# Three-pass out products for the convolution half, beside the attention

## What was changed

Both native products become split ones with `by_pool`. Their input `cgate` is split ahead of them: ScalarE writes `cg_hi` in two halves among its sixteen transpose copies (after steps 8 and 11), VectorE writes `cg_lo` over the old `cgate`. `cg_hi` lies where the queries' token-major copy (`q_tok`) lay, so all query transposes now come ahead of the key transposes. GpSimd computes the low parts of the 16 units a layer, behind its two memsets.

```diff
--- before.py
+++ after.py
@@ -56,6 +56,7 @@
 PAD = 2 * GRID - 1
 HEADS_AHEAD = 4
 MLSTM_FIRST = 3
+CG_STEPS = (8, 11)
 MEAN_STEPS = (2, 8, 13)
 LAST_MEAN_STEP = 1
 VAR_STEP = 3
@@ -88,6 +89,7 @@
         self.col, self.ada = col, ada
         self.early, self.last_early, self.by_pool = early, last_early, by_pool
         self.u0 = self.b0 = 0
+        self.after_pool = False
 
     def unit(self, i, k, u):
 
@@ -159,6 +161,8 @@
         W1 = W0 + 32
         mixsrc = at("mixsrc", W1, [P, KT, T])
         gate, cgate = mixsrc[:, 0:CT, :], mixsrc[:, CT:KT, :]
+        cg_lo = at("cg_lo", W1 + 8, [P, CT, T], F32R)
+        cg_hi = at("cg_hi", 80, [P, CT, T], F32R)
         scr = at("scr", W1, [P, KT, T])
         x_tok = at("x_tok", W1, [P, TT, DM])
         sq12 = at("sq12", W1 + 16, [P, 3, 2, T])
@@ -337,6 +341,7 @@
             if prods:
                 g.u0 = prods[-1].u0 + prods[-1].blocks * len(prods[-1].units)
                 g.b0 = prods[-1].b0 + prods[-1].blocks
+                g.after_pool = prods[-1].by_pool
                 g.unsplit = prods[-1].unsplit + prods[-1].native * prods[-1].blocks * len(prods[-1].units)
             prods.append(g)
             return g
@@ -365,9 +370,9 @@
             G["pw", l] = product("pw", a["w_pw"][l], 4, CB, full[0:2], 4, "a", conv, None, plain(0),
                                  ada=(3 + 3 * l, 24, 1))
 
-            G["outca", l] = product("outca", a["w_out"][l, DC:2 * DC], 4, CB, full[0:2], 4, "a", cgate, None, plain(0),
+            G["outca", l] = product("outca", a["w_out"][l, DC:2 * DC], 4, CB, full[0:2], 4, "a", cg_hi, cg_lo, plain(0), by_pool=True,
                                     ada=(4 + 3 * l, 0, 2))
-            G["outcb", l] = product("outcb", a["w_out"][l, DC:2 * DC], 4, CB, full[0:2], 4, "a", cgate, None, plain(DM // 2),
+            G["outcb", l] = product("outcb", a["w_out"][l, DC:2 * DC], 4, CB, full[0:2], 4, "a", cg_hi, cg_lo, plain(DM // 2), by_pool=True,
                                     ada=(4 + 3 * l, 16, 2))
             G["outm", l] = product("outm", a["w_out"][l, 0:DC], 8, CB, full[0:2], 4, "a", m_hi, m_lo, plain(0), last_early=True)
         w2 = a["w_in_2"][0]
@@ -646,6 +651,8 @@
                 link(pool.memset(qrT[ROPE:P], 0.0))
                 pool.memset(krT[ROPE:P], 0.0).then_inc(rope_padded, 1)
                 pool.wait_ge(rope_padded, l + 1)
+                split_low(G["outca", l])
+                split_low(G["outcb", l])
                 if l + 1 < LAYERS:
                     pool.wait_ge(gap_summed, l + 1)
                     pool.memset(acc_of(GAP_MOD[l + 1] + 1)[:], 0.0).then_inc(ada_zeroed, 1)
@@ -940,10 +947,15 @@
                 qk_root(1)
                 ahead(act, G["pw", l], prep, none)
                 for b in range(16):
-                    dst = (qnT, knT, qrT, krT)[b // 4]
-                    c = PQ + 2 * l + b // 4
-                    tr_copy(QK_TR[l] + b, dst[0:(P, ROPE)[b // 8], 2 * (b % 4):2 * (b % 4) + 2, :],
-                            par[:, c:c + 1] if b < 8 else 1.0)
+                    x, rope = b // 8, b // 4 % 2
+                    dst = ((qnT, qrT), (knT, krT))[x][rope]
+                    c = PQ + 2 * l + x
+                    tr_copy(QK_TR[l] + b, dst[0:(P, ROPE)[rope], 2 * (b % 4):2 * (b % 4) + 2, :],
+                            1.0 if rope else par[:, c:c + 1])
+                    if b in CG_STEPS:
+                        wait_out(act, G["pw", l])
+                        j = 4 * CG_STEPS.index(b)
+                        split_hi(cgate[:, j:j + 4, :], cg_hi[:, j:j + 4, :])
                 attend = attention(l, logit, probT)
 
                 def attend_and_split(_, s, l=l, attend=attend):
@@ -1105,6 +1117,8 @@
                     if done is not None and u == min(len(g.units), PARTS) - 1 - before[0].last_early > 0:
                         done()
                     if not g.native and not g.by_pool:
+                        if g.after_pool and k == 0 and u == 0 and isinstance(i, int):
+                            dve.wait_ge(w_split, n - g.unsplit)
                         dve.wait_ge(w_hi_done, n + 1 - g.unsplit)
                         sz = nk * g.cols
                         dve.tensor_tensor(w_lo[:, fixed % PARTS, 0:sz], w_raw[:, fixed % RAW, 0:sz],
@@ -1392,6 +1406,8 @@
                     if k == 1:
                         q_root()
                 through(g, pw_out)
+                for j in (0, 4):
+                    split_lo(cgate[:, j:j + 4, :], cg_hi[:, j:j + 4, :], cg_lo[:, j:j + 4, :])
                 dve.wait_ge(mask_done, 1)
                 attend = attention(l, logit, lambda h: [(slice(t, t + 1), ss[:, 1, t * NH + h:t * NH + h + 1]) for t in range(TT)],
                                    lambda h: causal[:],
@@ -1791,14 +1807,14 @@
                 multiply(G["pw", l], ready=(un_ready, lambda t: CT * l + t))
                 wait_out(pe, G["q", l])
                 for b in range(16):
-                    if b in (4, 8):
-                        pe.wait_ge(qk_ready, 2 * l + b // 4)
+                    if b == 4:
+                        pe.wait_ge(qk_ready, 2 * l + 2)
                     dst = tr_bank(QK_TR[l] + b)
-                    c0, c1 = ((0, NOPE), (NOPE, QK))[b // 8]
+                    c0, c1 = ((0, NOPE), (NOPE, QK))[b // 4 % 2]
                     for j in range(2):
                         for t in range(TT):
                             last = pe.transpose(dst[0:c1 - c0, j * T + t * P:j * T + (t + 1) * P],
-                                                (q_tok, k_tok)[b // 4 % 2][:, t, 2 * (b % 4) + j, c0:c1], ident[:])
+                                                (q_tok, k_tok)[b // 8][:, t, 2 * (b % 4) + j, c0:c1], ident[:])
                     last.then_inc(tr_ready, 1)
                 pe.wait_ge(tr_read, QK_TR[l] + 16)
 
@@ -1814,10 +1830,10 @@
                 wait_out(pe, G["pw", l])
                 pe.wait_ge(rope_padded, l + 1)
                 attend = attention(l, scores, lambda h, kt: v_tok[:, kt, h * P:(h + 1) * P], logit, probT, skip=True)
-                multiply(G["outca", l], attend)
+                multiply(G["outca", l], attend, ready=(mix_ready, lambda t: 4 * l + t // 4))
                 reduce_mod(3 * l + 3)
                 multiply(G["outcb", l], lambda _, s: attend(_, s + HALF_STEPS))
-                multiply(G["outm", l], ready=(mix_ready, lambda t: 2 * l + t // 4))
+                multiply(G["outm", l], ready=(mix_ready, lambda t: 4 * l + 2 + t // 4))
 
             norm(2)
             multiply(G["qb"], ready=(h_ready, lambda t: KT * 2 + t), by_tile=True)
@@ -1904,7 +1920,7 @@
             pe.wait_ge(o_read, NH * 3)
             multiply(G["out2b"], mlstm)
             head_sum(NHA - 1)
-            multiply(G["out2a"], ready=(mix_ready, lambda t: 2 * LAYERS + t // 2))
+            multiply(G["out2a"], ready=(mix_ready, lambda t: 4 * LAYERS + t // 2))
             norm(3)
             multiply(G["upa"], ready=(h_ready, lambda t: KT * 3 + t), by_tile=True)
             reduce_mod(11)
```

## The program it belongs to

```python
for l in range(DEPTH):                        # DEPTH = 2
    mod = c_act @ ada_w[l] + ada_b[l]         # shift, scale, gate
    h = rms_norm(x, norm_g[l]) * (1.0 + scale) + shift
    z = h @ w_in[l]
    ...
    q = concatenate([q[..., :NOPE_DIM], apply_rope(q[..., NOPE_DIM:], cos, sin)], axis=-1)
    k = concatenate([k[..., :NOPE_DIM], apply_rope(k[..., NOPE_DIM:], cos, sin)], axis=-1)
    attn = causal_block_attention(q, k, v)    # 8 heads
    mla_out = attn * silu(mla_gate)
    u = silu(layer_norm(causal_depthwise_conv(u, dw_w[l], dw_b[l]), ...))
    conv_out = (u @ w_pw[l] + b_pw[l]) * silu(conv_gate)
    y = concatenate([mla_out, conv_out], axis=-1) @ w_out[l]   # 2048 x 2048
    x = x + gate * y
```

## Baseline

| what | value |
|---|---|
| median of 3 runs | 2317.61 us (2315.53 to 2318.05) |
| the profiled execution's own time | 2316.93 us |
| its span | 2315.1 us |
| PE busy | 2170.8 us, 94% |
| DVE busy | 1733.4 us, 75% |
| ACT busy | 953.9 us, 41% |
| POOL busy | 214.0 us, 9% |
| GpSimd's low part of one unit, `w_lo<-w_raw,w_hi` 128x1024 | 64 of them, mean 2516 ns |
| HBM read over the span | 555.57 MB, 241 GB/s |

### Profiler output for the unedited kernel

How to read it: one execution, slowest core, us unless ns; L and a number is a source line. 1 busy time by engine, 2 the same in 40 slices (tenths; PEclk the granted TensorE clock), 3 DMA queues, 4 the chain that set the end, 5 groups by cost and what they waited for, 6 DMA issues and landing times.

```text
span 2315.1 us, 39250 instructions
## 1 busy us (share of the span) xinstructions
PE 2170.8 (94%) x15305; PEld 2043.6 (88%) x15305; DVE 1733.4 (75%) x2349; ACT 953.9 (41%) x1480; POOL 214.0 (9%) x130
## 2 busy tenths in 40 slices
PE   2389999999999999999999999899999999999997
PEld 2389997889999978999999987799999999988886
DVE  6989997797899967878858857778785666554554
ACT  2145445235444343354354422255544444343443
POOL 0000580000008500051000000000000000000000
PEclk9599999999999999999999999999999999999999
DMA  9989956795997587879949975257876555565553
GB/s 330 353 279 348 306 164 230 266 326 174 346 349 240 148 312 232 292 187 323 327 133 349 363 258 162 82 191 255 274 251 179 183 182 181 181 218 185 188 193 125
DMA packets 390350, 559.32 MB, mean 242 GB/s; under 512 B 25543, under 2 KB 316943, under 8 KB 389724
## 3 DMA queue, kind: packets, MB, share of 16 engines
q1 hardware_dynamic: 386304, 550.70, 72.1%
q0 software_dynamic: 1456, 4.28, 0.8%
q10 hardware_dynamic: 2476, 2.82, 0.4%
HBM read 555.57 MB, written 2.18 MB: 241 GB/s over the span
## 4 chain that ended last, share of the span: by engine, by line
PE 81%; DVE 7%; DMA 5%; ACT 3%; issue 3%; SPq 0%; ACTq 0%; POOL 0%; DVEq 0%; POOLq 0%
PE gemm L1626 77%; DMA w_raw<-in_w_in 2%; DMA ada_first<-in_ada_w 2%; DVE w_lo L1110 1%; PE bankO L1703 1%; DVE ada_even L1078 1%; ACT w_hi L764 1%; PE stat L1648 1%; DVE ada_odd L1078 1%; DVE ada_acc L1097 0%; PE bankS L1809 0%; PE bankS L1810 0%; DVE scr L1150 0%; PE bankO L1899 0%; PE bankT L1714 0%
## 5 line engine op out<-in xcount | busy, mean ns | idle before, releaser
L1626 PE MATMUL gemm<-h_hi,w_hi 128*128 128x256 f32 (+1 forms) x3312 | 947.5, 286 | 24.1 <-DVE h_lo L1155 19.0
L1626 PE MATMUL gemm<-h_lo,w_hi 128*128 128x256 f32 (+1 forms) x3312 | 943.2, 285 | 0.0
L1626 PE MATMUL gemm<-h_hi,w_lo 128*128 128x256 f32 (+1 forms) x3312 | 943.0, 285 | 0.0
L1110 DVE TENSOR_TENSOR w_lo<-w_raw,w_hi 128x1024 fp32r<-128x1024 f32 (+1 forms) x524 | 634.9, 1225 | 381.2 <-ACT w_hi L764 380.5
L764 ACT ACTIVATE w_hi<-w_raw 128x1024 fp32r<-128x1024 f32 (+1 forms) x588 | 604.0, 1041 | 693.9 <-PE gemm L1626 540.9
L1626 PEld LDWEIGHTS gemm<-h_hi,w_hi 128*128 128x128 f32 (+1 forms) x3312 | 638.2, 193 | 26.4 <-issue 21.6
L1626 PEld LDWEIGHTS gemm<-h_lo,w_hi 128*128 128x128 f32 (+1 forms) x3312 | 638.0, 193 | 0.6
L1626 PEld LDWEIGHTS gemm<-h_hi,w_lo 128*128 128x128 f32 (+1 forms) x3312 | 638.0, 193 | 0.3
L1078 DVE SCALAR_TENSOR_TENSOR ada_even<-ada_raw,c_act,ada_even 128x1024 f32<-128x1024 f32 x160 | 212.7, 1329 | 5.8 <-DMA ada_raw<-in_w_ada 2.5
L638 POOL TENSOR_TENSOR w_lo<-w_raw,w_hi 128x1024 fp32r<-128x1024 f32 x64 | 160.6, 2516 | 415.3 <-ACT w_hi L764 415.2
L1078 DVE SCALAR_TENSOR_TENSOR ada_odd<-ada_raw,c_act,ada_odd 128x1024 f32<-128x1024 f32 x128 | 171.8, 1342 | 5.6 <-DMA ada_raw<-in_ada_w 2.6
(11 more groups left out here) (323 smaller groups left out, 2633.0 us busy)
## 6 DMA issues: line engine op xcount, KB each, us to landing
w_raw<-in_w_in SPq DMA_DIRECT2D x264, 512.0 KB, 5.5
w_raw<-in_w_up SPq DMA_DIRECT2D x176, 512.0 KB, 3.6
ada_raw<-in_ada_w SPq DMA_DIRECT2D x160, 512.0 KB, 7.1
ada_raw<-in_w_ada SPq DMA_DIRECT2D x160, 512.0 KB, 5.0
w_raw<-in_w_out SPq DMA_DIRECT2D x96, 512.0 KB, 6.4
w_raw<-in_w_down SPq DMA_DIRECT2D x88, 512.0 KB, 3.7
ada_first<-in_ada_w SPq DMA_DIRECT2D x32, 512.0 KB, 8.8
ada_late<-in_w_ada SPq DMA_DIRECT2D x32, 512.0 KB, 5.2
```

Of the source, the lines that this page charges most:

```text
L1110: dve.tensor_tensor(w_lo[:, fixed % PARTS, 0:sz], w_raw[:, fixed % RAW, 0:sz], w_hi[:, fixed % PARTS, 0:sz].bitcast(F32), ALU.subtract).th ...
L1626: last = pe.matmul(half(g, k, q), left, right, start=(kt == 0 and j == 0), stop=(u == len(g.units) - 1 and t == nk - 1 and j == len(parts) ...
```

## A guess before measuring

The prediction took VectorE in the attention half and the DMA engines in the other as bounds; 2.3 us gained less 1.5 us lost a layer, 1.6 us over two layers, gave 2316.0 us, range 2306 to 2325 us.

## Timing with the edit

Slower: a run takes 1.4% more time than it did.

The changed kernel takes 2347.13 us (median of 4 runs, 2345.78 to 2351.43) against 2317.11 us before: 30 us or 1.4% slower, ratio 1.0136 with a 95% interval of 1.0124 to 1.0148. The profiled execution took 2345.78 us.

A forecast was written before the change was run, and what follows sets the result against it.

The forecast's parts named there:

- GpSimd needs 2.5 us for a low part, well inside a period of 4 to 6 us: In the attention stage, GpSimd's low part of each weight unit was to fit within the time per unit.
- the sum: Per layer, 2.3 us gained less 1.5 us lost: 0.8 us faster, 1.6 us over two layers.
- the strongest way to a slower kernel: GpSimd's passes slow VectorE, or split weights reach TensorE late: 4 us a layer, 2325 us; slower by over 0.2% had 0.22.
- the 19 us of shorter TensorE work: 32 units of the two products, each 0.6 us shorter when split (2.9 against 3.5 us), if nothing else held the stage.
- forecast gain of 2.3 us a layer: Faster TensorE, chiefly in the DMA-bound half (2 to 3 us allowed); the eight attention units give almost nothing.
- The loss at the start: Two input splits of 1.06 us ahead of ScalarE's last copy delay the first unit 2.1 us, net 1.5 us a layer.
- VectorE's splits of the input fall into its idle time before the first scores: At the stage's start, VectorE's low splits of the input were to fit its idle time; no cost was counted.

## Looking back

### Why the prediction was wrong

- **The main cause: GpSimd's passes hold VectorE up, in a stage where VectorE had little idle time left.** With the 16 passes a layer cut from 1024 to 16 columns and everything else of the change in place, the kernel took 2319.5 us and not 2347.1 us; with only the passes added to the kernel before, on memory that nobody reads, it took 2353.8 us and not 2316.7 us. A VectorE instruction with both inputs in SBUF (the additions of the modulation, the input's low parts) or a scaling from SBUF to SBUF (the negated maxima, the softmax scaling) that starts while a GpSimd pass runs stands still until the pass is over: two negations of 0.17 us ended 0.02 and 0.03 us after the pass, an addition of 1.28 us ended 1.1 us after it. In the first layer's stage these grew by 9.2, 5.9 and 1.9 us, and the new low parts of the input took 4.4 us instead of 2.5 us.
- The step that failed is "GpSimd needs 2.5 us for a low part, well inside a period of 4 to 6 us". It priced the pass as supply for TensorE alone, and in that it was right: none of TensorE's waits in the stage, 16.9 us in the first layer, is for a low part by GpSimd. It put what the pass does to VectorE at nothing in the sum. The forecast did name this as the strongest way to a slower kernel, at 4 us a layer; it measured 13.8 us a layer (27.6 us less with the passes shortened, over two layers).
- The price stood in the trace of the kernel before. There the same kind of additions already ran beside GpSimd's passes, in an earlier stage (start us, length):

```profile
255.44 13.49 DVE L1078 SCALAR_TENSOR_TENSOR ada_odd<-ada_raw,c_act,ada_odd 128x1024 f32<-128x1024 f32 x4 [0.52 <-DMA ada_raw<-in_ada_w]
```

```profile
258.12 17.82 POOL L638 TENSOR_TENSOR w_lo<-w_raw,w_hi 128x1024 fp32r<-128x1024 f32 x6 [0.29 <-ACT w_hi L764]
```

Four additions took 13.49 us and not 5.1 us, and six passes 17.82 us and not 14.4 us. In the stage of the change VectorE was busy 5.79 us of 6 with TensorE's period at 5.7 us, so it had hardly any idle time to take such a hold up in. As an estimate, sixteen passes of 2.4 us could hold it up to 38 us a layer; it came to 17 us in the first.

- The forecast that VectorE, the DMA engines and the wait for `m_lo` would keep most of the 19 us of shorter TensorE work from showing was right. With the passes cut to 16 columns and the split products in place, the kernel took 2319.5 us. With the input's splits and the new order of transposes alone, and the products still native, it took 2320.4 us: about 1 us apart in all, intervals overlapping. TensorE, early at the end of the convolution half, waited 5.5 us for `m_lo` there. The forecast gain of 2.3 us a layer was too high.
- The loss at the start was right in size. The forecast put it at 2.1 us a layer, or 1.5 us with the 0.6 us that a shorter first unit gives back; with the input's splits alone and native units it measured 1.8 us a layer. But "VectorE's splits of the input fall into its idle time before the first scores" held only with GpSimd quiet: with the short passes VectorE still waited 2.9 us for the first scores. In the changed kernel TensorE had the first scores ready at 441.5 us and VectorE took them up at 444.77 us (440.26 us before): the two additions ahead of them took 6.13 us beside two GpSimd passes instead of 2.67 us.
- In the changed kernel the rest of the first layer's stage, from the first scores to the second `m_lo`, took 84.9 us for 74.3 us: 10.6 us more. With the 4.5 us by which the first scores were late that is the layer's 15.2 us. VectorE's longer instructions behind the first scores add up to 13.5 us (17.0 less 3.5 us ahead of them), so some 3 us were taken up by idle time that VectorE had before.
- With VectorE making the 16 low parts itself and no GpSimd pass, 19.5 us more work a layer, the kernel took 2342.5 us, 4.6 us less than the changed one. Whether GpSimd makes the low parts or VectorE does, the cost lands on VectorE.

### What to carry to other kernels

Before a pass is given to GpSimd, look at what VectorE does in that stage: if it is near its limit, and its instructions have two SBUF inputs or scale from SBUF to SBUF, the pass can cost it about as much as doing the pass, as it did here. Look in the trace at hand for a stage where the two already run together. The same passes beside VectorE instructions that read one input from PSUM cost those nothing here, so a good place for them in one stage says nothing about another. A held instruction shows as a longer record and not as idle time: compare the mean of one instruction between stages, and its end with the end of the other engine's record.

### What the runs showed of the hardware

A GpSimd pass that reads SBUF and a VectorE instruction of the kinds named above exclude each other for the length of an instruction, and the one that comes first holds the other. A negation of 0.17 us behind a pass took up to 1.88 us. GpSimd is held too: its passes took 2.36 us alone and up to 3.46 us where an addition was under way. When VectorE issued two additions back to back, a waiting pass got in between them: the first took 1.28 us, the pass that had begun 0.1 us behind it 3.42 us, and the second addition 3.23 us.

The Trainium skill, page "SBUF — State Buffer", section "Who interferes with whom", states this: VectorE and GpSimd share one pair of ports as an exclusive lock, an instruction of VectorE with two SBUF inputs contends with a GpSimd instruction that reads SBUF, `tensor_scalar` can do so through its two-port mode, and `tensor_reduce` does not. This case's traces agree for the operations seen here: additions of 1.28 us took up to 3.36 us, negations of 0.17 us up to 1.88 us, and the reductions 0.686 us on average before and after. The ports themselves no run shows.

In an earlier stage of the kernel before, GpSimd passes of the same size (2.40 us each) run beside the convolution's taps, which read one input from PSUM. VectorE's costliest group there, 330 to 360 us:

```profile
L1306 DVE SCALAR_TENSOR_TENSOR bankT<-u_pad,dwT,bankT 128x256 f32<-128x256 f32 x41 | 16.1, 472 | 0.0
```

The taps took 472 ns here, and 481 to 483 ns at the median over the whole kernel before: nothing is held.

TensorE's granted clock fell around its longer waits. In the changed kernel it was 0.50 (1.2 GHz of 2.4) from 522 to 528 us, where TensorE waited 5.2 us for `m_lo`. It was 0.73 from 444 to 450 us, around a wait of 2.3 us, and 0.72 from 498 to 504 us, behind another of 2.3 us. From 468 to 474 us, with TensorE busy 4.54 us of 6 in shorter pieces, it was 1.00. The unit behind the 5.2 us took 4.68 us and not 2.88 us. This is a consequence of VectorE's delay and hardly adds to it: that unit ended at 529.78 us, and the next one had to wait for VectorE's second `m_lo` until 529.71 us in any case. What the lower clock cost in the other two places was not measured.
